# A two-block kernel with its feed-forward and final stages re-sequenced: PSUM bank order, splitting of operands, and sums of squares

### Which function is being tuned?

```python
def second_block(x, p, ...):
    ...
        ga, gb = jnp.split(jax.nn.sigmoid(zm), 2, axis=-1)
        h = h + (ga * y_a + gb * y_b) @ w_out[i]          # "wo"

        v = rmsnorm(h, g_ffn[i]) @ w_up[i]                # "fg", "fv": 2 x 2816 columns
        v = causal_dwconv(v, ffn_conv_w[i], ffn_conv_b[i])   # 3 taps
        v_gate, v_val = jnp.split(v, 2, axis=-1)
        h = h + (jax.nn.gelu(v_gate) * v_val) @ w_down[i]    # "gf", "gh", "dn": 22 slices of 128

        gate = jax.nn.sigmoid(rmsnorm(h, g_ple[i]) @ w_ple_gate[i])   # "pg"
        h = h + gate * (p[i] @ w_ple[i])                  # "e"
    return rmsnorm(h, g_final)                            # "st5", "yt", "o"
```

### What does the change do?

It alters the order of work in these places; the arithmetic is the same.

- `hold` no longer rotates the list of banks to start at the next one; the counter runs on over the shortened list.
- The last two sums of squares of the third norm come after k = 4 of the first up product, not k = 2.
- ScalarE computes the inverse root of that norm ahead of the split of the second up chunk, not behind it. VectorE splits quarter 1 of the first up chunk one step earlier.
- At the start of the down product, ScalarE makes three high parts during slice 19 instead of four, and the fourth in the loop. VectorE makes the low parts of n = 1 and n = 3 after all 22 slices, not beside slice 20.
- At the end, the small sums come earlier among the gate products, and the transposes one product earlier; the last sums come behind the transposes of tiles 4 to 6, and the square and the scaled copy of tile 6 come behind the last sigmoid.

```diff
             def hold(key, *reader):
                 o = take(key, *reader)
-                i_ = turn["i"] % len(turn["order"])
-                turn["order"] = [x_ for x_ in turn["order"][i_:] + turn["order"][:i_] if x_ != bank_of[key]]
-                turn["i"] = 0
+                turn["order"] = [x_ for x_ in turn["order"] if x_ != bank_of[key]]
                 return o
...
-                    if k == 2:
+                    if k == 4:
                         for f_, *arg in between:
                             f_(*arg)
...
                 if j == 0:
                     st5 = hold(("st", 5), "a_fin", "root")
-                elif j == 1:
                     token_sums(0)
                     token_sums(1)
+                elif j == 1:
                     token_sums(2)
+                    token_sums(3)
+                    out_rows(0, (0, 1, 2, 3))
                 elif j == 2:
-                    token_sums(3)
                     token_sums(4)
-                    out_rows(0, (0, 1, 2, 3))
-            token_sums(5)
-            token_sums(6)
             out_rows(1, (4, 5, 6))
-            token_sums(7)
+            for d in (5, 6, 7):
+                token_sums(d)
             out_rows(1, (7,))
             let_go(("st", 5))
...
+            inverse_root(rstd3, 3, "a_ffn")
             a_divide(a, UP + 1)
-            inverse_root(rstd3, 3, "a_ffn")
...
                 if t == 19:
-                    for n in range(4):
+                    for n in range(3):
                         hidden_high(n)
 
             for n in range(44):
                 h, kk = divmod(n, 22)
-                if n and n + 3 < 44:
+                if n + 3 < 44:
                     hidden_high(n + 3)
...
             for d in range(8):
-                if d > 4:
-                    squared(d - 1)
                 a.wait_ge(s["v_ple"], val("v_ple", "sg", d))
                 up(a.activation(fg[d % 2], fg[d % 2], ACT.Sigmoid), "a_ple", "pg", d)
-                for q in {3: (0, 1), 4: (2, 3)}.get(d, ()):
+                for q in {3: (0, 1), 4: (2, 3), 5: (4,), 6: (5,), 7: (6,)}.get(d, ()):
                     squared(q)
...
                     for d_ in range(4):
                         gained(3, d_, col["g_ffn"])
+                    v_divide(v, UP, [1])
                 if d == 4:
-                    v_divide(v, UP, [1])
                     gained(3, 4, col["g_ffn"])
...
             for t in range(22):
-                if t == 20:
-                    hidden_low(1)
                 token_scaled("fg", t)
                 token_scaled("fv", t)
-                if t == 20:
-                    hidden_low(3)
...
+            hidden_low(1)
             for n in range(44):
                 h, kk = divmod(n, 22)
-                if n and n + 3 < 44:
+                if n + 3 < 44:
                     hidden_low(n + 3)
...
-                if d == 6:
+                if d == 5:
                     for t in range(4):
                         v.wait_ge(s["pe_fin"], val("pe_fin", t, 0))
                         up(v.tensor_copy(OUTT[:, t, 0:512], bank("o", t, 0)[:, :]), "v_fin", "half", t)
```

### What did one profiled run look like?

How to read it: one execution, slowest core, us unless ns; L and a number is a source line. 1 busy time by engine, 2 the same in 40 slices (tenths; PEclk the granted TensorE clock), 3 DMA queues, 4 the chain that set the end, 5 groups by cost and what they waited for, 6 DMA issues and landing times.

```text
span 2236.8 us, 23724 instructions
## 1 busy us (share of the span) xinstructions
PE 2064.0 (92%) x9948; PEld 1280.4 (57%) x9948; DVE 940.7 (42%) x1317; ACT 569.0 (25%) x879; POOL 363.0 (16%) x249
## 2 busy tenths in 40 slices
PE   5999999799999898899889879988999999999998
PEld 2888777433333333333424224765687778888877
DVE  3667575311101111111111103776886467776554
ACT  3434223100000000000000003336534333334453
POOL 4122021000000000000000001114623323235440
PEclk8998999899999999999999999998999999999998
DMA  9353116499999999999999992331122322332220
GB/s 329 143 178 131 39 39 263 184 400 422 427 428 427 428 427 428 428 427 428 427 427 427 428 426 109 89 97 25 51 101 76 122 75 82 107 103 77 104 94 38
DMA packets 105520, 529.05 MB, mean 237 GB/s; under 512 B 13571, under 2 KB 41961, under 8 KB 80584
## 3 DMA queue, kind: packets, MB, share of 16 engines
q1 hardware_dynamic: 104840, 527.09, 58.9%
q0 software_dynamic: 576, 0.46, 0.1%
HBM read 525.43 MB, written 2.10 MB: 236 GB/s over the span
## 4 chain that ended last, share of the span: by engine, by line
PE 81%; DVE 6%; DMA 6%; issue 3%; ACT 2%; POOL 1%; SPq 0%; ACTq 0%; DVEq 0%
PE bank L959 21%; PE bank L582 13%; PE bank L583 13%; PE bank L584 13%; PE bank L1008 6%; DMA f<-in_w_gate_dram 5%; PE bank L920 3%; PE bank L933 3%; PE bank L593 2%; DVE f L2271 1%; DVE r L383 1%; PE bank L1199 1%; PE bank L828 1%; PE bank L1167 1%; PE bank L774 1%
## 5 line engine op out<-in xcount | busy, mean ns | idle before, releaser
L959 PE MATMUL bank<-f,high 128*64 128x512 f32 x2048 | 474.9, 610 | 48.2 <-issue 31.2
L390 POOL TENSOR_TENSOR r<-f,r 128x1024 fp32r<-128x1024 f32 (+3 forms) x86 | 233.9, 2739 | 1606.5 <-ACT r L377 1570.2
L582 PE MATMUL bank<-r 128*128 128x512 f32 (+1 forms) x1016 | 405.4, 399 | 18.9 <-DVE r L1888 8.5
L583 PE MATMUL bank<-r 128*128 128x512 f32 (+1 forms) x1016 | 400.3, 394 | 0.0
L584 PE MATMUL bank<-r 128*128 128x512 f32 (+1 forms) x1016 | 399.5, 393 | 0.0
L959 PEld LDWEIGHTS bank<-f,high 128*64 128x64 f32 x2048 | 152.3, 139 | 340.3 <-issue 325.2
L2195 DVE SCALAR_TENSOR_TENSOR f<-bank,low,f 128x512 f32<-128x512 f32 x64 | 48.0, 751 | 509.5 <-PE bank L933 509.5
L1008 PE MATMUL bank<-f,high 128*64 128x512 f32 x1024 | 231.4, 611 | 17.8 <-issue 17.8
L582 PEld LDWEIGHTS bank<-r 128*128 128x128 f32 (+1 forms) x1016 | 191.9, 189 | 72.7 <-issue 21.3
L1378 ACT ACTIVATE high<-bank 128x512 f32<-128x512 f32 (+2 forms) x93 | 51.5, 583 | 683.8 <-PE bank L593 339.9
L383 DVE TENSOR_TENSOR r<-f,r 128x1024 fp32r<-128x1024 f32 (+3 forms) x86 | 194.5, 2295 | 60.2 <-ACT r L377 60.2
(11 more groups left out here) (372 smaller groups left out, 1973.6 us busy)
## 6 DMA issues: line engine op xcount, KB each, us to landing
f<-in_w_down_dram SPq DMA_DIRECT2D x66, 2048.0 KB, 21.3
f<-in_w_up_dram SPq DMA_DIRECT2D x64, 2048.0 KB, 21.7
f<-in_w_gate_dram SPq DMA_DIRECT2D x63, 2048.0 KB, 21.2
f<-in_w_in_dram SPq DMA_DIRECT2D x14, 2048.0 KB, 7.9
f<-in_w_up_dram SPq DMA_DIRECT2D x22, 1024.0 KB, 7.0
high<-in_w_ada_dram SPq DMA_DIRECT2D x32, 512.0 KB, 5.5
f<-in_w_ada_dram SPq DMA_DIRECT2D x4, 2048.0 KB, 19.4
f<-in_w_out_dram SPq DMA_DIRECT2D x4, 2048.0 KB, 8.0
```

What stands on the lines that cost most here:

```text
L390: up(g.tensor_tensor(low_part(c)[:, z], whole(c)[:, z], high_part(c)[:, z].bitcast(F32), ALU.subtract), "lo_g", c, i)
L582: pe.matmul(o, wh, xh, start=first, stop=False)
L583: pe.matmul(o, wl, xh, start=False, stop=False)
L959: ins = pe.matmul(o[64 * e:64 * e + 64, :], xsT[p % 2][:, 2 * k + r, 64 * e:64 * e + 64], ws[e](2048 * r + 512 * fc), start=k == 0 and r = ...
```

### How fast was the old version?

| | before |
|---|---|
| median of 3 executions | 2237.51 us (2232.55 to 2238.53) |
| the profiled execution's own time | 2238.53 us |
| its span in the profile | 2236.8 us |
| PE busy | 2064.0 us (92%) |
| DVE busy | 940.7 us (42%) |
| ACT busy | 569.0 us (25%) |
| POOL busy | 363.0 us (16%) |
| chain that ended last, share of PE | 81% |

### What happened to the run time?

New time over old: 1.012, so slower.

The changed kernel takes 2261.11 us (2256.65 to 2264.32), the kernel before, in the same comparison, 2235.03 us. The ratio is 1.012, with a 95% interval of 1.0086 to 1.0155, so the change costs about 26 us (19 to 35 by the interval). The forecast was 2252 us.

The account below looks back on a forecast made before the run. The prediction took TensorE's order of issue to set the end, the change mattering only where TensorE waits. Terms of 9.6 (down product), 1.2 (third up chunk) and 4.1 (end) summed to 14.9 us, giving 2252 us, range 2245 to 2258.

Parts of the forecast that it names:

- the bank order: The changed turn of the PSUM banks in hold: claimed to cost nothing that could be seen.
- slice 1 alone: Start of down product: low part ready near 2040, wanted at 2031.9; some 8 us of waiting plus 1.6 for slow matmuls.
- the third up chunk: Third chunk of the up product: TensorE's existing 2.15 us wait for VectorE was to grow by 1.2 us.
- how late VectorE starts the first slice: Up product: the later inverse root delays the second chunk's split, so VectorE starts its slices about 1.2 us later.
- the square of tile 6 behind the last sigmoid: Kernel end: tile 6's square and copy move behind the sigmoid, with transposes and three sums following; 2.3 us more.
- the first sums, placed ahead of their squares: Kernel end: first sums sit one product earlier, where ScalarE has not yet made the squares; 1.8 us.

### Why was the prediction wrong?

The forecast was a loss of 14.9 us, the loss is 26 (2235.03 to 2261.11 us). The direction and the kind of cause (TensorE waits for operands that other engines now make later) were right, but one of the two large waits was missed, and a step that was said to be free is part of its cause.

The main causes are two waits of TensorE, 17.65 us of the 25.7 us by which the traces differ from the output projection to the end:

- **A new order of PSUM banks together with a later addition on VectorE: 8.66 us**, in the stretch from the first sums of squares of the third norm to its third pair, at the end of the output projection. The prediction said that the bank order costs nothing that could be seen; this is the step that failed. `hold` takes a bank out of the turn, and since the counter now runs on over a shorter list, the next bank differs. The product of output slice 6 then got the bank of slice 4, only two products old, where before it got one free for long. And VectorE adds slice 4 to the residual, which frees that bank, behind a 2.54 us split that the change had moved ahead. TensorE stood for 6.12 us, and matmuls ran at half clock behind it (granted 0.50). With the old turn of the banks alone put back, this stretch took 14.41 us again, as before, with the split still moved; with the split alone put back a wait of 1.92 us was left and the stretch took 16.58 us, where the changed kernel has 23.07. So the split alone costs nothing, the banks alone 2.2 us, and both 8.66. The prediction put the bank order at nothing without a reason, and it does not mention the moved split.
- **The low parts of slices 1 and 3 of the down product, made behind the last slice: 8.99 us**, in the stretch from the first down matmul to the first sum of the fourth norm (84.37 us before, 93.36 after). The forecast was 9.6 us, and the wait was 7.17 us where 8 was forecast. But the prediction named slice 1 alone. With slice 1 put back alone a wait of 3.39 us came up at slice 3 and only 5.3 us returned; with both put back, and the high part of slice 3 with them, the stretch was 84.38 us. A long wait covers a second one behind it: slice 3 is late as well, but by the time TensorE is let go and comes to it, its operand is there.

The smaller terms were forecast too small:

- At the third up chunk 1.2 us were forecast, as growth of TensorE's wait of 2.15 us for VectorE, and 2.06 came, on another wait. The one for VectorE was 2.15 us again; the one just ahead of it, for the quarter that GpSimd splits, grew from 0.35 to 2.40 us. The step mis-sized is how late VectorE starts the first slice behind the later inverse root and split: before, its first scaling started 25.56 us behind the sums that end the output projection (1781.60 to 1807.16), after 27.69 us (1786.17 to 1813.86), which is 2.13 us more. The next two slices follow in step on VectorE and ScalarE (1820.62 and 1827.38 us), and ScalarE makes the high part of the third chunk behind the third slice (from 1831.76 us, 2.10 us later than before by the same count). GpSimd's quarter waits for that, so all of it came through there. That the later inverse root is the reason is read from these rows; no run put it back.
- At the end, 2.3 us were forecast for the square of tile 6 behind the last sigmoid, and 3.8 came. With ScalarE's order alone put back the stretch from the end of the last gate product to the end of the kernel was 13.63 us, against 13.62 before and 17.43 in the changed kernel. Behind the wait of 2.78 us for the scaled copy the transposes ran slower: twelve took 2.80 us where they had taken 1.51, as this row of TensorE's timeline shows. In the run with both low parts put back they took 1.50 us behind the same wait, and the stretch was 15.91 us, 2.3 more than before, as forecast; so the term missed the slow transposes.

```profile
2243.91 2.80 PE L1346 MATMUL bank<-low,high 128*128 128x128 f32 x12 [2.78 <-ACT high L1821]
```

- For the first sums, placed ahead of their squares, 1.8 us were forecast. The wait is there in every run that kept them so, 1.72 us. What it costs stays open: the stretch from the last sums of the fourth norm to the end of the last gate product took 55.71 to 59.03 us in seven runs with that order, and 56.72 before, depending on how many slow matmuls fell into it. The 2.2 us of the changed kernel compare two executions that both had such matmuls there.

Without the missed 8.66 us the stretches add to 17.0 us, near the 14.9 of the forecast. With the three costly parts put back together (banks, down product, ScalarE's squares) the kernel took 2240.64 us, a ratio of 1.0023 (1.001 to 1.0036) to the kernel before. So they carry most of the loss of 26 us. What is left, the later inverse root and the early sums, was not tried by itself.

The rows of VectorE around the 6.12 us wait also show why a small move on a half-idle engine can hold a busy one. The addition needed only its product, which had ended, yet it sat behind a scaling that had waited 8.57 us for ScalarE, in both kernels, and now also behind the split, which itself waited 1.66 us for ScalarE and took 2.54. The Trainium skill's page "PSUM — Partial Sum Buffer", section "Engine vs sequencer instructions", says that the queues of ScalarE, VectorE and GpSimd are strictly first in, first out, and that matmuls start in program order; this trace agrees, with 6.12 us.

### What carries over to other kernels?

Price the edits of one change together, not one by one: a later reader of a buffer cost nothing here by itself, a shorter distance to its reuse 2.2 us, and both together 8.66. When buffers are taken in a ring and one is held back, follow the counter by hand for the next few takes and ask of each buffer when its last reader runs in the new order. Behind a long wait look for the next operand that would have been late as well; removing the first wait brings back only what the second one leaves, here 5.3 of 9.0 us.

### What did the runs show of the hardware?

A wait of TensorE costs more than its length, but not always. Mean granted clock in windows of the changed kernel (columns: window, length, then busy time and count of PE, PEld, DVE, ACT and POOL, granted clock, DMA share, GB/s), just behind the waits of 6.12 and 7.17 us and at the end:

```profile
1771.00:1774.00 3.00, 2.90 (x7) 2.33 (x8) 2.21 (x3) 0.72 (x1) 1.66 (x1) 0.50 0.00 0
2046.00:2049.00 3.00, 3.00 (x7) 2.33 (x8) 0.40 (x1) 0.00 (x0) 0.00 (x0) 0.50 0.00 0
2243.00:2250.00 7.00, 6.09 (x40) 5.93 (x40) 1.53 (x4) 3.03 (x6) 0.00 (x0) 0.76 0.01 2
```

In the first two windows the clock was at its lower level (0.50, 1.2 GHz), and matmuls started 0.43 us apart instead of 0.227, for 3 to 5 us; the 0.76 of the third is a mean over both levels. So the waits of 6.12 and 7.17 us cost 8.66 and 8.99 us. Behind the wait of 1.92 us that was left with the old split order the matmuls went on 0.23 us apart, and it cost 2.17 us. Behind the wait of 3.39 us that was left with the low part of slice 1 alone put back they did too, and it cost 3.70 us. Yet behind one of 2.15 us in the kernel before they ran slowly for some 3 us (1832.94 to 1836.10). So the length of a wait alone does not tell whether slow matmuls follow it. The Trainium skill's page "TensorE: Matmul & The Clock Gate", section "What's actually happening", has the engine throttled by default and released by activity, with two levels of clock; the two levels agree with the 0.50 of these windows and the 1.00 of an undisturbed one (1740 to 1760 us of the changed kernel).
